# PEER retrieval: the product of hits and key numbers on GpSimd, its sum one head later, eight heads written out

### What is the reference?

```python
q = (xb @ w_q).reshape(t, PEER_HEADS, 2, PEER_HALF)
s = jnp.einsum('thsk,shnk->thsn', q, keys).astype(jnp.float32)
sv, si = lax.top_k(s, PEER_TOPK)                       # 16 of 128 keys, for each of two halves
comb = (sv[:, :, 0, :, None] + sv[:, :, 1, None, :]).reshape(t, PEER_HEADS, PEER_TOPK * PEER_TOPK)
cv, ci = lax.top_k(comb, PEER_TOPK)                    # 16 of 256 sums
i1 = jnp.take_along_axis(si[:, :, 0], ci // PEER_TOPK, axis=-1)
i2 = jnp.take_along_axis(si[:, :, 1], ci % PEER_TOPK, axis=-1)
eid = (i1 * N_KEYS + i2).reshape(t, PEER_HEADS * PEER_TOPK)
gate = jax.nn.softmax(cv, axis=-1).reshape(t, PEER_HEADS * PEER_TOPK)
...
```

### What was edited?

The product is GpSimd's, in one instruction for each head, between the subtractions of the next head but one and those of the next. VectorE signals it after the comparison (`compared`), goes on with the normalisation of the gates, and does the sum and the copies of both key numbers (`lookups`) in the next head, behind its first top-16; those of the last head come after the loop. The loops of GpSimd and VectorE are written out.

```diff
         @block.gpsimd
         def _(pool):
-            with pool.Fori(0, PH) as i:
+            def low(i):
                 for s in range(2):
                     pool.wait_ge(hi_ready[s], i + 1)
                     nc.gpsimd.tensor_tensor(wlo[:, s].rearrange("p k n -> p (k n)"),
...
+            low(0)
+            for i in range(PH):
+                if i + 1 < PH:
+                    low(i + 1)
+                pool.wait_ge(compared, i + 1)
+                h4 = hit[:].rearrange("p (c r) a e -> p c r (a e)", c=2 * NC)
+                nc.gpsimd.tensor_tensor(h4, h4, bcast(index2[:].rearrange("p c a e -> p c (a e)"), 2,
+                                                      [P, 2 * NC, HALFK, 2 * TOPK]), ALU.mult).then_inc(hit_ready, 1)
+
         @block.vector
         def _(dve):
...
+            def lookups(i):
+                dve.wait_ge(hit_ready, i + 1)
+                nc.vector.tensor_reduce(out[:, 0:2].rearrange("p s c (r e) -> p (s c r) e", e=2),
+                                        hit[:].rearrange("p q a e -> p q e a"), AX.X, ALU.add)
+                dve.drain()
+                for n in range(2):
+                    nc.vector.tensor_copy(picks[:, :, n, i * TOPK:(i + 1) * TOPK], out[:, n])
+                dve.drain()
+
+            for i in range(PH):
                 dve.wait_ge(score_ready, 2 * i + 2)
                 dve.sem_inc(seen, 1)
                 top16(nc, dve, score[:].rearrange("p s c n -> p (s c) n"), spare[:],
                       best[:].rearrange("p s c r -> p (s c) r"), index[:].rearrange("p s c r -> p (s c) r"))
                 dve.sem_inc(score_free, 2)
+                if i:
+                    lookups(i - 1)
...
                 nc.vector.tensor_tensor(hit[:], bcast(place[:].rearrange("p s (r e) -> p (s r) e", e=2), 2, pairs),
-                                        bcast(ranks[:], 1, pairs), ALU.is_equal)
-                dve.drain()
-                h4 = hit[:].rearrange("p (c r) a e -> p c r (a e)", c=2 * NC)
-                nc.vector.tensor_tensor(h4, h4, bcast(index2[:].rearrange("p c a e -> p c (a e)"), 2,
-                                                      [P, 2 * NC, HALFK, 2 * TOPK]), ALU.mult)
-                dve.drain()
-                nc.vector.tensor_reduce(out[:, 0:2].rearrange("p s c (r e) -> p (s c r) e", e=2),
-                                        hit[:].rearrange("p q a e -> p q e a"), AX.X, ALU.add)
-                dve.drain()
+                                        bcast(ranks[:], 1, pairs), ALU.is_equal).then_inc(compared, 1)
                 dve.wait_ge(powered, i + 1)
                 nc.vector.tensor_reduce(total[:], out[:, 2], AX.X, ALU.add)
                 dve.drain()
...
                 nc.vector.tensor_tensor(out[:, 2], out[:, 2], bcast(total[:], 2, [P, NC, TOPK]), ALU.mult)
                 dve.drain()
-                for n in range(3):
-                    nc.vector.tensor_copy(picks[:, :, n, bass.ts(i, TOPK)], out[:, n])
+                nc.vector.tensor_copy(picks[:, :, 2, i * TOPK:(i + 1) * TOPK], out[:, 2])
                 dve.drain()
+            lookups(PH - 1)
```

More of the change, by code:

```diff
@@ L1824, in peer_retrieval_phase @@
         score_seen, seen, centred, powered = sem("scores_copied"), sem("scores_seen"), sem("centred"), sem("exp_ready")
+        compared, hit_ready = sem("places_compared"), sem("hits_ready")
+        pairs = [P, 2 * NC * HALFK, TOPK, 2]
         ps = k.ps
@@ L1918, in _ @@
                 nc.vector.tensor_copy(ranks[:, :, e], k.c("iota")[:, 0:TOPK])
-            with dve.Fori(0, PH) as i:
+            dve.drain()
[6 more added lines that the diff above has]
+                    nc.vector.tensor_copy(picks[:, :, n, i * TOPK:(i + 1) * TOPK], out[:, n])
+                dve.drain()
+            for i in range(PH):
                 dve.wait_ge(score_ready, 2 * i + 2)
@@ L1959, in _ @@
                 dve.drain()
-                pairs = [P, 2 * NC * HALFK, TOPK, 2]
                 nc.vector.tensor_tensor(hit[:], bcast(place[:].rearrange("p s (r e) -> p (s r) e", e=2), 2, pairs),
-                                        bcast(ranks[:], 1, pairs), ALU.is_equal)
-                dve.drain()
-                h4 = hit[:].rearrange("p (c r) a e -> p c r (a e)", c=2 * NC)
-                nc.vector.tensor_tensor(h4, h4, bcast(index2[:].rearrange("p c a e -> p c (a e)"), 2,
-                                                      [P, 2 * NC, HALFK, 2 * TOPK]), ALU.mult)
-                dve.drain()
-                nc.vector.tensor_reduce(out[:, 0:2].rearrange("p s c (r e) -> p (s c r) e", e=2),
-                                        hit[:].rearrange("p q a e -> p q e a"), AX.X, ALU.add)
-                dve.drain()
+                                        bcast(ranks[:], 1, pairs), ALU.is_equal).then_inc(compared, 1)
                 dve.wait_ge(powered, i + 1)
```

### What did one profiled run look like?

How to read it: one execution, slowest core, us unless ns; L and a number is a source line. 1 busy time by engine, 2 the same in 40 slices (tenths; PEclk the granted TensorE clock), 3 DMA queues, 4 the chain that set the end, 5 groups by cost and what they waited for, 6 DMA issues and landing times. The chain is left out here.

```text
span 5779.6 us, 79343 instructions
## 1 busy us (share of the span) xinstructions
PE 4648.6 (80%) x28690; PEld 4283.1 (74%) x28690; DVE 4033.4 (70%) x7722; ACT 1786.4 (31%) x2400; POOL 1078.0 (19%) x636
## 2 busy tenths in 40 slices
PE   4577776856469999999588888887864579999998
PEld 3577775755369989998578888886864478899996
DVE  0355555359869999999355555555378869999997
ACT  0233332212443333333222222221221633333333
POOL 0111110011014333332100000000011023333332
PEclk8688988977679999999799999998976789999999
DMA  9111100211289999998100000000110399999996
GB/s 386 47 37 37 37 34 8 77 33 33 87 315 405 391 384 404 408 401 342 56 26 26 26 26 26 26 19 21 60 41 25 145 359 398 387 401 405 405 402 251
DMA packets 287577, 1068.94 MB, mean 185 GB/s; under 512 B 24241, under 2 KB 130993, under 8 KB 214321
## 3 DMA queue, kind: packets, MB, share of 16 engines
q0 software_dynamic: 73728, 536.90, 22.9%
q1 hardware_dynamic: 176816, 395.50, 18.7%
q10 hardware_dynamic: 36864, 134.23, 5.9%
HBM read 1004.16 MB, written 62.39 MB: 185 GB/s over the span
## 5 line engine op out<-in xcount | busy, mean ns | idle before, releaser
L2205 POOL DMA_INDIRECT dense_ring<-in_peer_uv,rows x512 | 774.2, 1512 | 1822.1 <-DVE dense_total L2335 1225.5
L2219 PE MATMUL psum<-peer_in_hi,dense_u_hi 128*128 128x384 f32 x2048 | 691.9, 338 | 65.3 <-DVE dense_u_lo L2317 65.2
L2219 PE MATMUL psum<-peer_in_hi,dense_u_lo 128*128 128x384 f32 x2048 | 691.0, 337 | 0.0
L2219 PE MATMUL psum<-peer_in_lo,dense_u_hi 128*128 128x384 f32 x2048 | 689.7, 337 | 0.0
L2335 DVE SCALAR_TENSOR_TENSOR dense_total<-dense_ring,dense_scaled,dense_total 128x1024 f32<-128x1024 f32 x508 | 629.0, 1279 | 0.1
L2322 DVE SCALAR_TENSOR_TENSOR dense_ring<-dense_ring,tokens 128x1024 f32<-128x1024 f32 x512 | 623.5, 1218 | 0.0
L2230 PE MATMUL psum<-dense_v_hi,dense_a_hi 128*128 128x512 f32 x1536 | 598.4, 390 | 10.4 <-DVE dense_a_lo L2351 10.2
L2230 PE MATMUL psum<-dense_v_hi,dense_a_lo 128*128 128x512 f32 x1536 | 602.5, 392 | 0.0
L2230 PE MATMUL psum<-dense_v_lo,dense_a_hi 128*128 128x512 f32 x1536 | 601.9, 392 | 0.0
L2219 PEld LDWEIGHTS psum<-peer_in_hi,dense_u_hi 128*128 128x128 f32 x2048 | 387.7, 189 | 77.4 <-DVE dense_u_lo L2317 67.8
L2317 DVE TENSOR_TENSOR dense_u_lo<-dense_u,dense_u_hi 128x1024 fp32r<-128x1024 f32 x256 | 313.6, 1225 | 156.4 <-ACT dense_u_hi L2271 151.8
(11 more groups left out here) (373 smaller groups left out, 9974.3 us busy)
## 6 DMA issues: line engine op xcount, KB each, us to landing
dense_u<-in_peer_u SPq DMA_DIRECT2D x256, 512.0 KB, 9.5
dense_v<-in_peer_uv ACTq DMA_DIRECT2D x256, 512.0 KB, 8.9
mod_w<-in_w_mod SPq DMA_DIRECT2D x24, 2048.0 KB, 16.4
gate_matrix<-gate_stage SPq DMA_DIRECT2D x12, 4096.0 KB, 11.2
dense_g<-gate_matrix SPq DMA_DIRECT2D x128, 384.0 KB, 12.6
gdn_w<-in_gdn_w_in SPq DMA_DIRECT2D x48, 512.0 KB, 3.5
ssd_w<-in_ssd_w_in SPq DMA_DIRECT2D x40, 512.0 KB, 3.5
top_w<-in_peer_w_q SPq DMA_DIRECT2D x32, 512.0 KB, 3.9
```

What stands on the lines that cost most here:

```text
L2205: nc.gpsimd.indirect_dma_start(out=ring[:, s % RING], out_offset=None, in_=uv_dram, in_offset=bass.IndirectOffsetOnAxis(ap=rows[:, s // NG ...
L2219: last = nc.tensor.matmul(out, w[:, b, cut], parts[x][:, kt], start=(kt == 0 and m == 0), stop=(kt == KT - 1 and m == 2))
```

### How long did it take before?

| | |
|---|---|
| median of 3 runs | 5791.54 us |
| profiled execution, own time | 5781.69 us |
| its span | 5779.6 us |
| busy: PE, PEld, DVE, ACT, POOL | 80%, 74%, 70%, 31%, 19% |
| first comparison to the end of the last copy, first layer | 1257.5 to 1479.9 us |
| comparison, product, sum: instructions | 16 each, 8 in each layer |

### Faster or slower?

The kernel needs nearly the same time, 0.44% more.

The changed kernel took 5809.99 us (median of 11 runs, 5789.42 to 5818.49) against 5782.46 us for the kernel before in the same comparison (11 runs, 5764.54 to 5799.26): a ratio of 1.0044, 95% interval 1.0029 to 1.0058. It is slower by about 25 us (17 to 34). The profiled execution's span went from 5779.6 to 5810.7 us.

The account below looks back on a forecast made before the run. VectorE was taken to bound retrieval: a head of 27.7 + 5.3 us less about 0.3, 32.7 us. Seven periods (+14 us) and the end (about 4) gave +18 us a layer, +36 for two: 5827 us, range 5798 to 5848.

Parts of the forecast that it names:

- VectorE sets the pace, and the product is worth what it took there: Retrieval: VectorE bounds the head, 31.22 us; without the product and its gap it needs 31.22 - 3.56 = 27.7 us.
- The normalisation waits for the product: Retrieval, each head: VectorE's normalisation comes about 0.5 us after GpSimd's 5.8 us product starts and waits some 5.3 us.
- The head and the sum: Retrieval: head 32.7 us, seven periods +14 us, about 4 us more after the last comparison; +18 us a layer.
- The scores would come early enough: Retrieval: the delayed low parts of the weights still bring the next scores about 3 us before they are needed.
- What would happen without the hold: Retrieval: normalisation not held up, head about 28.7 us, bounded by later scores, kernel near 5772 us; chance of faster 0.10.

### Why was the prediction right?

The time was forecast slower, 5827 us with a range of 5798 to 5848, and was 5809.99 us. **The main cause is a wait on VectorE.** Since the product of hits and key numbers runs on GpSimd, the normalisation of the gates on VectorE, issued 0.4 us after the product begins, stands still until the product ends. It takes 4.70 us in place of 0.24 us in seven of eight heads of each layer. With the product released only after the normalisation it took 0.24 us again, and the kernel 5772.89 us (ratio to before 0.9971, 0.9957 to 0.9985). With the product cut in two instructions it took 2.29 us, and the kernel 5780.19 us (0.9981, 0.9963 to 0.9998). The Trainium skill, "SBUF — State Buffer", section "SBUF: two separate sides", calls the pair of memory ports that VectorE and GpSimd share an exclusive lock: of a GpSimd instruction and a VectorE instruction that has two inputs in SBUF or runs in a two-port mode, whichever starts first has the pair for the whole instruction. The traces agree: 4.70 us beside a product of 5.01 us, 2.29 us beside a half of 2.60 us.

A head below is the time from one head's product to the next's, and the retrieval stage of a layer runs from GpSimd's first subtraction to the first instruction behind retrieval.

- **VectorE sets the pace, and the product is worth what it took there.** Right. Without the waiting, VectorE's head in the changed kernel is 31.50 - 4.46 = 27.04 us; 27.4 was forecast, the written-out loops included. The loops were put at 0.3 us a head; written out alone, with the product left on VectorE, the head fell from 31.22 to 30.61 us, so they give 0.6.
- **The normalisation waits for the product.** Right as a mechanism. The size was off: the product was put at 5.8 us, at the rate of GpSimd's fp32 subtractions (4.67 us for 2048 elements, 2.28 ns each), and took 5.01 us for 2560 fp16 elements, 1.96 ns each. The wait so came to 4.46 us, not 5.3.
- **The head and the sum.** These two terms made the forecast head too long, 32.7 us against 31.50. From the first comparison to the last it was to be 14 us longer in a layer and was 6.6 (221.35 against 214.79). (Of the seven periods before, one early one and the last were short, 29.34 and 29.23 us, not two early ones; their sum was read rightly.) What follows the last comparison was to be 4 us longer and was 2.7 (10.3 against 7.6). Instead of +18 us a layer the retrieval stage gained 9.1 us, +18 us in both. That is within the measured +25 us (17 to 34). The forecast also stood on 5791.54 us for the kernel before, the median of three runs; beside the changed kernel it took 5782.46 us. So 9 of the 17 us by which 5827 was too high come from there.
- **Where the loss comes from.** It comes with the product's move to GpSimd, not with the written-out loops: with the loops written out and the product and its sum left on VectorE the first layer's retrieval stage took 259.9 us, in the changed kernel 275.9. Seven holds (7 x 4.46 = 31.2 us a layer) and a wait of 4.4 us in the first head are more than the product took on VectorE, 17.9 us a layer with the loops written out. The difference, 17.7 us, is near the 16.0 us by which the stage grew.
- **The scores would come early enough.** Forecast with about 3 us to spare; right behind the first head, where VectorE waits for no score and no exponential. In the third head the exponential, which stands behind the next scores, ended at 1320.06, and VectorE came to it 2.7 us later, at 1322.75. In the first head it was overlooked that VectorE reaches the exponential sooner without product and sum: it waits 4.4 us for it, once a layer. That costs as much as the hold it replaces there.
- **What would happen without the hold.** The forecast of 28.7 us a head and 5772 us, bounded by later scores, was met with the product released after the normalisation: 28.9 us and 5772.89 us. That the time fits so closely is in part luck, since it too was reckoned from 5791.54 us. And it is no gain of the product's move. Written out alone, with the product on VectorE, the kernel took 5776.41 us, and the retrieval stage was 259.9 us in both. The time that VectorE saves returns as waits, in the first layer 14.1 us for the exponential and 4.8 us for the last product.

### What carries over to other kernels?

Before work goes from VectorE to GpSimd, look at what VectorE issues while the other engine runs: one small instruction that cannot run beside it can cost the rest of the GpSimd instruction, here 4.46 us for 0.24 us of work, and shows as busy time, not as a wait. Start the GpSimd instruction behind such a one, or cut it into pieces. And see what stands behind the moved work on its new queue: here the weights' low parts and, through them, the scores and the exponential.

### What did the runs show of the hardware that was not expected?

An instruction with one tensor input and a scalar for each partition (128x16, fp32) is held up by GpSimd like one with two tensors, and a train of them is held again and again. Five in place of the normalisation took 4.63, 2.38, 2.41, 0.22 and 0.22 us, 9.52 us together, beside a product and two subtractions, and 4.81 us together beside a product alone.

Other instructions were not held. Copies of 128x80 fp32 elements took 0.23 and 0.24 us inside a subtraction (three, from 1295.97 to 1296.49 in the kernel before; the subtraction ran from 1295.66 to 1298.03), as without one. A reduction and a reciprocal of the changed kernel's first head took 0.24 us (from 1263.89) and 0.19 us (from 1264.20) inside a product that ran from 1259.61 to 1264.63. Ten top-8 searches beside the subtractions took 2.03 us as ever. Which property of the scalar form makes the difference was not tried.

GpSimd's product of fp16 elements, one of its inputs repeated, ran at 1.96 ns an element, its fp32 subtraction at 2.28 ns. What makes the difference is not shown.
